# A hybrid decoder layer: retention's normed rows transposed by a DMA, the group norm's weights folded into the output weights, and the samples' key mask on ScalarE

## The edit

`rows_tr` on TensorE and `mixed_rows` on ScalarE are gone. SyncE issues a DMA transpose of `ro` straight into `MIXT`, chunks 4 to 7, and what reads those chunks or rewrites `ro` waits for its landing. The group norm's weights are multiplied once into chunks 4 to 7 of the output weights, by ScalarE in turn 2 of its loop. `key_mask` moves from GpSimd (one instruction over 1024 columns) to ScalarE (two of 512 columns).

```diff
 # SyncE
+            def mixed_rows(j):
+                t = ORDER[j]
+                n = rows(t)
+                w.wait_ge("dve_ro", j)
+                mixed_landed(w, j - 1)
+                e.dma_start_transpose(out=MIXT[:, 4:8, mcol(t):mcol(t) + n], in_=ro[:n, :]).then_inc(
+                    S["d_mx%d" % (j % 2)], 16)
...
             for i in range(3, NORD + 3):
+                if i - 2 <= NORD - 1:
+                    mixed_rows(i - 2)
                 if i >= 4:
                     store_x1(i - 3)
...
 # GpSimd
-            def key_mask(c):
-                w.wait_ge("pe_skv", c - 1)
-                w.wait_ge("pool_k", 1)
-                e.tensor_tensor(out=km[:64, c % 2, :, :, :],
-                                in0=kS[:64, :].rearrange("p (h e) -> p h e", h=8).unsqueeze(2).to_broadcast([64, 8, 2, 64]),
-                                in1=seqmask[:64, c, :].unsqueeze(1).unsqueeze(3).to_broadcast([64, 8, 2, 64]),
-                                op=ALU.mult).then_inc(S["pool_km"], 1)
...
 # TensorE
             def out_proj(j, cb):
-                w.wait_ge("act_mixt", j)
-                w.wait_ge("d_wout", 32)
+                mixed_landed(w, j)
+                w.wait_ge("act_wo", 1)
...
-            def rows_tr(j):
-                n = rows(ORDER[j])
-                w.wait_ge("dve_ro", j)
-                pr = pbf(0 if j == SIDX else 3).rearrange("p (k n) -> p k n", k=8)
-                for hp in range(4):
-                    ins = e.transpose(out=pr[:, hp, :n], in_=ro[:n, hp * 128:(hp + 1) * 128], identity=ident[:n, :n])
-                ins.then_inc(S["pe_rotr"], 1)
...
                     project(i, 2, 2, "pe_v")
-                    w.wait_ge("act_mixt", i - 2)
+                    w.wait_ge("act_sg", i - 1)
                     project(i, 3, 3, "pe_g")
...
-                w.wait_ge("act_sg", i)
-                rows_tr(i - 1)
...
 # ScalarE
-            def mixed_rows(j):
-                w.wait_ge("pe_rotr", j)
-                w.wait_ge("dve_par", 2)
+            def scale_wout():
+                w.wait_ge("d_wout", 32)
                 w.wait_ge("dve_par", 2)
                 for hp in range(4):
-                    ins = e.activation(out=MIXT[:, 4 + hp, mcol(t):mcol(t) + n],
-                                       in_=pbf(0 if j == SIDX else 3).rearrange("p (k n) -> p k n", k=8)[:, hp, :n],
-                                       func=AF.Copy,
+                    ins = e.activation(out=WOUT[:, 4 + hp, :], in_=WOUT[:, 4 + hp, :], func=AF.Copy,
                                        scale=rng[:, hp:hp + 1])
-                ins.then_inc(S["act_mixt"], 1)
+                ins.then_inc(S["act_wo"], 1)
+            def key_mask(c):
+                w.wait_ge("pe_skv", c - 1)
+                w.wait_ge("pool_k", 1)
+                for s2 in range(2):
+                    ins = e.activation(out=km[:64, c % 2, :, s2, :], in_=kS[:64, :].rearrange("p (h e) -> p h e", h=8),
+                                       func=AF.Copy, scale=seqmask[:64, c, s2:s2 + 1])
+                ins.then_inc(S["act_km"], 1)
...
                 if i - 1 != SIDX:
                     state_copy(i - 1)
-                if i >= 2:
-                    mixed_rows(i - 1)
+                if i == 2:
+                    scale_wout()
+                if i - SIDX < 8:
+                    key_mask(i - SIDX)
```

More of the change, by code:

```diff
@@ L157 @@
     "pe_tr1", "pe_h", "pe_c", "pe_b", "pe_q", "pe_k", "pe_v", "pe_g", "pe_qtr", "pe_ktr", "pe_sc", "pe_pv", "pe_kv",
-    "pe_rotr", "pe_skv", "pe_wo0", "pe_wo1", "pe_tr2", "pe_gate", "pe_up", "pe_dn0", "pe_dn1", "pe_dz", "pe_zs",
-    "act_sq1", "act_xs1", "act_hsb", "act_cacc", "act_csq", "act_Sbf", "act_sg", "act_QK", "act_mixt",
+    "pe_skv", "pe_wo0", "pe_wo1", "pe_tr2", "pe_gate", "pe_up", "pe_dn0", "pe_dn1", "pe_dz", "pe_zs",
+    "act_sq1", "act_xs1", "act_hsb", "act_cacc", "act_csq", "act_Sbf", "act_sg", "act_km", "act_QK", "act_wo",
     "act_sq2", "act_xs2", "act_gu", "act_silu", "act_ysq", "act_zsq",
@@ L164 @@
     "pool_head", "pool_r1", "pool_car", "pool_q", "pool_k", "pool_S", "pool_gn", "pool_cg",
-    "pool_r2", "pool_qz", "pool_kz", "pool_km", "pool_So", "pool_rf",
+    "pool_r2", "pool_qz", "pool_kz", "pool_So", "pool_rf",
 )
@@ L170 @@
     "d_wret", "d_wout", "d_s0bf", "d_s00", "d_s01",
-    "d_t20", "d_t21", "d_t22", "d_gu0", "d_gu1", "d_gu2", "d_wd", "d_gf",
+    "d_t20", "d_t21", "d_t22", "d_mx0", "d_mx1", "d_gu0", "d_gu1", "d_gu2", "d_wd", "d_gf",
     "o_x0", "o_x1", "o_x2", "o_x3", "o_y0", "o_y1", "o_y2", "o_y3", "d_xz", "d_gz", "d_pairs", "o_z0", "o_z1", "o_nrs0", "o_nrs1", "o_nc", "o_nrp",
@@ L414, in columns2_ready, with mixed_landed @@
                 w.wait_ge("dve_xt2", j - N2_DMA)
+        def mixed_landed(w, j):
+            for r in range(2):
+                if (j + r) // 2:
+                    w.wait_ge("d_mx%d" % r, 16 * ((j + r) // 2))
         def y_stored(w, j):
@@ L676, in pool_prog @@
             state_decay(0)
-            key_mask(0)
             q_sum(2)
@@ L696, in pool_prog @@
                     sample_decay(i - SIDX - 2)
-                if 0 <= i - SIDX < 8:
-                    key_mask(i - SIDX)
                 if i in (10, 12, 14):
@@ L710, in pool_prog @@
             rsqrt2(last)
-            w.wait_ge("pe_rotr", last)
+            mixed_landed(w, last)
             w.wait_ge("o_nrs0", 16 * 4)
@@ L879, in out_proj_samples @@
             def out_proj_samples():
-                w.wait_ge("act_mixt", SIDX)
-                w.wait_ge("d_wout", 32)
+                mixed_landed(w, SIDX)
+                w.wait_ge("act_wo", 1)
                 for kc in range(8):
@@ L910, in sample_products @@
             def sample_products(c):
-                w.wait_ge("pool_km", c + 1)
+                w.wait_ge("act_km", c + 1)
                 w.wait_ge("pool_kz", 1)
@@ L956, in pe_prog @@
             w.wait_ge("dve_rq", 3)
-            rows_tr(1)
             queries_keys_tr(3)
@@ L1005, in gate_up @@
                     w.wait_ge("dve_xt2", last - N2_DMA)
-                    w.wait_ge("act_mixt", last)
+                    w.wait_ge("act_sg", last)
                 w.wait_ge("dve_ht", gu_prev(k) + 1)
@@ L1029, in pe_prog @@
             norm2_tr(last - 1)
-            w.wait_ge("act_mixt", last - 1)
-            rows_tr(last)
             gate_up(4)
@@ L1162, in state_copy @@
                 e.copy(out=Sbf[64:128, :, 64:128], in_=S32[64:128, :, :]).then_inc(S["act_Sbf"], 1)
-            def mixed_rows(j):
-                t = ORDER[j]
-                n = rows(t)
-                w.wait_ge("pe_rotr", j)
+            def scale_wout():
+                w.wait_ge("d_wout", 32)
                 w.wait_ge("dve_par", 2)
                 for hp in range(4):
-                    ins = e.activation(out=MIXT[:, 4 + hp, mcol(t):mcol(t) + n],
-                                       in_=pbf(0 if j == SIDX else 3).rearrange("p (k n) -> p k n", k=8)[:, hp, :n],
-                                       func=AF.Copy,
+                    ins = e.activation(out=WOUT[:, 4 + hp, :], in_=WOUT[:, 4 + hp, :], func=AF.Copy,
                                        scale=rng[:, hp:hp + 1])
-                ins.then_inc(S["act_mixt"], 1)
+                ins.then_inc(S["act_wo"], 1)
[6 more added lines that the diff above has]
+                ins.then_inc(S["act_km"], 1)
             for i in range(1, NORD):
@@ L1221, in act_prog @@
             silu(3)
-            mixed_rows(last)
             silu(4)
@@ L1394, in normed_rows @@
                 w.wait_ge("pool_cg", j)
-                w.wait_ge("pe_rotr", j - 1)
+                mixed_landed(w, j - 1)
                 e.tensor_tensor(out=ro[:n, :].rearrange("p (h e) -> p h e", h=8),
```

## The program it belongs to

```python
def _layer(x, ...):
    xn = _rmsnorm(x, norm1_g)
    z = xn @ w_in                                   # conv gates, h, q, k, v, g
    conv_out = b_gate * conv                        # gated short convolution, 512 columns
    o, S_new = _retention(qh, kh, vh, ret_state, log_gamma)      # 8 heads of 64
    mu = jnp.mean(o, axis=-1, keepdims=True)
    var = jnp.mean(jnp.square(o - mu), axis=-1, keepdims=True)
    o = ((o - mu) * lax.rsqrt(var + GN_EPS)).reshape(N, L, RET_DIM) * ret_norm_g
    ret_out = (jax.nn.silu(g) * o).astype(x.dtype)               # the normed rows
    x = x + jnp.concatenate([conv_out, ret_out], axis=-1) @ w_out
    xn = _rmsnorm(x, norm2_g)
    x = x + (jax.nn.silu(xn @ w_gate) * (xn @ w_up)) @ w_down
```

## Where the time went without the edit

| | |
|---|---|
| time, median of 3 | 814.26 us (814.15 to 814.70) |
| profiled execution | 814.5 us, span of the slowest core 812.6 us |
| TensorE busy | 783.9 us, 96% of the span |
| VectorE, ScalarE, GpSimd busy | 352.3, 311.5, 197.0 us |
| chain that ended last | TensorE 85% |
| retention, 140 to 225 us | TensorE 82.3 of 85 us busy, GpSimd 67.0, VectorE 65.3, ScalarE 41.9 |
| retention, 225 to 290 us | TensorE 64.6 of 65 us busy, VectorE 48.6, ScalarE 38.4, GpSimd 36.5 |

### One profiled run, no edit

How to read it: one execution, slowest core, us unless ns; L and a number is a source line. 1 busy time by engine, 2 the same in 40 slices (tenths; PEclk the granted TensorE clock), 3 DMA queues, 4 the chain that set the end, 5 groups by cost and what they waited for, 6 DMA issues and landing times.

```text
span 812.6 us, 14018 instructions; the slowest of 8 cores (809.3 to 812.6 us)
## 1 busy us (share of the span) xinstructions
PE 783.9 (96%) x4948; PEld 422.2 (52%) x4948; DVE 352.3 (43%) x575; ACT 311.5 (38%) x630; POOL 197.0 (24%) x240
## 2 busy tenths in 40 slices
PE   3999999899999999999999999999999999999996
PEld 2786454455555454555555555555555544444444
DVE  4687667787787686422222222222222213322222
ACT  3487222455555566424344343434434111111111
POOL 5015116877865645200000101000000000000000
PEclk9999999999999999999999999999999999999999
DMA  8885957245656443155253342513120023233311
GB/s 176 164 253 127 190 88 134 72 148 143 166 136 136 123 127 79 53 166 101 52 93 64 68 88 53 104 27 53 27 42 11 3 79 105 113 121 105 121 59 65
DMA packets 38612, 81.95 MB, mean 101 GB/s; under 512 B 17088, under 2 KB 18880, under 8 KB 37776
## 3 DMA queue, kind: packets, MB, share of 16 engines
q1 hardware_dynamic: 29920, 53.12, 21.4%
q0 software_dynamic: 8400, 27.79, 20.3%
q10 hardware_dynamic: 224, 0.15, 0.1%
HBM read 85.70 MB, written 19.60 MB: 130 GB/s over the span
## 4 chain that ended last, share of the span: by engine, by line
PE 85%; issue 3%; DMA 3%; DVE 3%; ACT 2%; POOL 2%; DVEq 0%; SPq 0%; POOLq 0%; ACTq 0%
PE pb L1009 19%; PE pb L1013 19%; PE pb L1054 19%; PE pb L763 11%; PE pb L754 6%; PE pb L875 6%; DMA sb_X<-xp 2%; DMA sb_wd<-cwb 1%; POOL sb_gst L650 1%; PE pb L746 1%; ACT sb_gu L1146 1%; PE pb L1065 1%; PE pb L865 1%; DVE sb_ht L1347 1%; DVE sb_ht L1350 1%
## 5 line engine op out<-in xcount | busy, mean ns | idle before, releaser
L1009 PE MATMUL pb<-sb_xt,sb_gu 128*128 128x422 bf16 (+1 forms) x880 | 175.5, 342 | 1.4 <-DVE sb_wd L1415 1.4
L1013 PE MATMUL pb<-sb_xt,sb_gu 128*128 128x422 bf16 (+1 forms) x880 | 175.5, 342 | 0.0
L1486 DVE TENSOR_TENSOR sb_ht<-pb,sb_sgate 128x422 bf16<-128x422 f32 (+1 forms) x110 | 65.9, 599 | 248.5 <-PE pb L1013 243.9
L1054 PE MATMUL pb<-sb_wd,sb_ht 128*128 128x512 bf16 x704 | 152.1, 379 | 0.0
L1209 ACT ACTIVATE sb_sgate<-pb 128x422 f32<-128x422 f32 (+1 forms) x110 | 57.5, 523 | 181.9 <-PE pb L1009 181.9
L1009 PEld LDWEIGHTS pb<-sb_xt,sb_gu 128*128 128x128 bf16 x880 | 85.3, 97 | 73.0 <-issue 1.6
L1013 PEld LDWEIGHTS pb<-sb_xt,sb_gu 128*128 128x128 bf16 x880 | 85.4, 97 | 72.2
L763 PE MATMUL pb<-sb_ht,sb_xt 128*128 128x512 bf16 (+1 forms) x528 | 121.7, 383 | 0.7 <-DVE sb_X L1408 0.4
L1054 PEld LDWEIGHTS pb<-sb_wd,sb_ht 128*128 128x128 bf16 x704 | 68.9, 98 | 83.0
L754 PE MATMUL pb<-sb_xt,sb_wd 128*128 128x512 bf16 (+3 forms) x672 | 90.7, 294 | 2.3 <-DVE sb_xt L1261 2.3
L763 PEld LDWEIGHTS pb<-sb_ht,sb_xt 128*128 128x128 bf16 (+1 forms) x528 | 50.3, 99 | 56.4 <-issue 3.4
(11 more groups left out here) (133 smaller groups left out, 710.0 us busy)
## 6 DMA issues: line engine op xcount, KB each, us to landing
sb_X<-xp SPq DMA_DIRECT2D x32, 512.0 KB, 4.7
yp<-sb_X SPq DMA_DIRECT2D x32, 512.0 KB, 2.7
sb_gu<-gub POOLq DMA_DIRECT2D x22, 512.0 KB, 6.2
sb_X<-yp SPq DMA_DIRECT2D x16, 512.0 KB, 3.9
sb_wd<-wdb POOLq DMA_DIRECT2D x11, 512.0 KB, 8.2
sb_ht<-wretb POOLq DMA_DIRECT2D x4, 1024.0 KB, 23.7
sb_wd<-cwb POOLq DMA_DIRECT2D x12, 256.0 KB, 9.1
sb_wd<-srT SPq DMA_DIRECT2D x8, 256.0 KB, 3.0
```

The lines of the kernel that those rows point to most:

```text
L1009: ins = e.matmul(PB[bg][:, :c1 - c0], lhsT=GU[:, f % 3, kc, 0:128], rhs=XT[:, kc, c0:c1], start=(kc == 0), stop=(kc == 7))
L1013: ins = e.matmul(PB[bu][:, :c1 - c0], lhsT=GU[:, f % 3, kc, 128:256], rhs=XT[:, kc, c0:c1], start=(kc == 0), stop=(kc == 7))
L1054: ins = e.matmul(PB[bk][:n, :], lhsT=HT[:, f, mcol(t):mcol(t) + n], rhs=WD[:, f, cb * 512:(cb + 1) * 512], start=(f == 0), stop=(f == NFF ...
L1486: e.tensor_tensor(out=HT[:, f, c0:c1], in0=PB[gu_banks(k)[1]][:, :c1 - c0], in1=sgate[:, k % 2, :c1 - c0], op=ALU.mult).then_inc(S["dve_ht ...
```

## Timing with the edit

About level: a run takes 0.2% more time than it did.

The kernel after takes 815.75 us (815.14 to 817.52, 20 runs) against 814.26 us for the kernel before (20 runs): ratio 1.002, 95% interval 1.0013 to 1.0026. It is slower by 1.5 us. A few runs of the kernel before, beside the experiments, came out 2 to 8% longer, with a lower granted clock on a part of the cores, so the ratios are those of the other runs.

A forecast was written before the change was run, and what follows sets the result against it. The prediction took TensorE to bound the retention stage, from about 130 to 350 us, with a second loop almost as long. Its terms summed as 814.3 - 3.4 - 0.4 + 3.8 = 814.3 us, range 811.2 to 817.3 us.

The forecast's parts named there:

- no change: Whole kernel: time within 0.2% of the kernel before, chance 0.42; faster had 0.33, slower 0.25.
- The two opposing terms: Retention stage: gain of 3.4 us from transposes taken off TensorE, against 3.8 us delay from scaling output weights on ScalarE.
- The sum of 0: Whole kernel: 814.3 - 3.4 - 0.4 + 3.8 = 814.3 us, gains and delay cancelling.
- The delay of the squares: Second tile, ScalarE: scaling (4.6 us) and key mask (1.1 us) move squares from 142.94 to near 146.7 us, 3.8 us late.
- The key mask on ScalarE: Moved from GpSimd in place of scaled evictions: worth little either way; about 1.1 us within the squares' delay.
- The gain per tile: Retention stage, four transposes fewer on TensorE: 0.1 to 0.36 us per tile, about 0.24, over some 14 tiles: 3.4 us.
- the second loop: Retention stage: projection, VectorE, GpSimd's power, normed rows, residual; almost as long as TensorE's own, limiting the gain per tile.
- The last tile's transposes: Inside the feed-forward part: taking them off TensorE gives another 0.4 us.
- The DMA transpose is hidden: Between normed rows and the output projection that reads them: about 8 us available, so it should be hidden.

## Looking back

### Why the prediction was right or wrong

I predicted 814.3 us, in a range of 811.2 to 817.3 us, with "no change" as the likeliest case; the kernel takes 815.75 us, slower by 1.5 us (0.13% to 0.26%). The range held, and 1.5 us is 0.18%, just inside the 0.2% that I had called no change. The two opposing terms were of the right kind: a gain per tile against a delay from the scaling. The sum of 0 went with a gain sized 1.5 us too large (3.8 us with the last tile's, against 2.3 us), a delay sized 0.6 us too large and a fall of the clock of 1.1 us that it left out: 1.5 - 0.6 + 1.1 = 2.0 us. So part of the closeness is luck, as one error hid a part of the others.

The main cause of the outcome is the scaling of the output weights on ScalarE. Its four copies take 4.27 us and cannot start before the load lands, at 136.5 to 140.7 us over the cores, and ScalarE's later work, the squares of the second tile, is wanted at about 142 us. On the slowest core the squares start 3.9 us after the centring that feeds them (141.84 to 145.72 us). With the scaling left out, so that the output weights are used unscaled, and all else of the change kept, the kernel takes 811.3 us, 4.45 us less and 3.0 us under the kernel before. With the scaling alone put into the kernel before, it takes 2.0 us more than that kernel. The wait for the load without the copies costs nothing: that kernel takes 811.45 us. The Trainium skill, page "TensorE: Matmul & The Clock Gate", section "Architectural detail: the array is 16× 32×32, not 1× 128×128", says that ScalarE takes its queue strictly in order; the trace agrees, as the squares stood ready for 3.9 us behind scaling and mask.

- *The delay of the squares, put at 3.8 us, reaches the end almost whole.* Right in kind, and close in size: the distance from the first tile's sums of squares to the second's grew by 3.2 us, from 8.4 to 11.7 us in the median over the cores. The four copies took 4.27 us against my 4.6, and the mask 1.32 us against the 1.1 that the sum held.
- *TensorE's clock.* This was not in the sum. In the kernel before, TensorE stood 1.7 us for the normed rows at this place, made the four transposes, stood another 0.2 to 0.4 us and went on, and the clock fell on 2 of 8 cores. Now it stands once for the weights (3.1 us on the slowest core) and once, without a break, for the residual addition (2.6 us), and the clock fell on all 8 cores. The distance from the second tile to the third grew from 12.1 to 14.3 us in the median over the cores. Between the slowest cores it grew only from 13.7 to 14.8 us, as the slowest core of before had such a fall too. In the median over the cores of this one execution the way from the first tile to the seventeenth is 3.1 us longer, but its cores also reached the first tile 0.8 us earlier. Over all recorded runs of the kernel after, and 18 of the kernel before, the middle core is 1.7 us slower (812.3 against 810.6 us) and the slowest 1.5 us (813.9 against 812.4 us), so the 3.1 us is not the typical cost.
- *The key mask on ScalarE, worth little in itself, and 1.1 us within the delay.* Too low. With the mask back on GpSimd the kernel took 813.83 us, 1.9 us less. One mask costs 1.3 us, close to the term. But the second one stands behind the scaling and ahead of the squares, on the one path that was already late, and it carries the lower clock into the fourth tile's projection on more cores (8 with it, 3 without it).
- *The gain per tile, put at 0.24 us over 14 tiles, 3.4 us.* The measured gain over those turns is 2.2 us in the median over the cores, 2.3 us between the slowest cores. I read 0.36 us between the start of the transposes and the next projection as their price, and 0.14 us between the residual addition and that projection as a bit of slack. Both readings were wrong. Where TensorE never waits, the four transposes cost 0.22 us, which is just what each of the turns of tiles 3 to 9 gained (74.3 to 73.0 us for six). And the 0.14 us is no slack but the time of the handoff: in the kernel after, where TensorE waits for that addition, the projection again starts 0.15 us after it. So in several of the later turns the second loop was already as long as TensorE's own. Of the last eight turns on the slowest core of before, two of 12.6 us and one of 12.3 us came down to 12.1 us; the other five gained less than 0.1 us, or grew where a late DMA transpose was waited for. Taking the transposes away gave just 0.8 us over eight turns. With the first residual addition moved ahead of the normed rows on VectorE, those eight turns shrank by another 1.1 us and the kernel took 812.4 us.
- *The last tile's transposes, 0.4 us.* By the time they take where TensorE is busy, 0.22 us; from the seventeenth tile to the end both kernels show 482.4 us on their slowest core, so that no gain can be seen there.
- *The DMA transpose is hidden, with about 8 us to spare.* Right for all but one tile. It lands 2.7 us after its issue (median), and without the scaling the kernel with the DMA transposes is 3.0 us faster than before. But one landed only after 7.8 us on the slowest core; TensorE waited 0.35 to 0.67 us for it on seven of eight cores, and that turn grew by 0.3 to 0.6 us. This is part of the gain that is missing.

The sum as measured on the slowest cores is 3.2 + 1.1 - 2.3 = 2.0 us, less 0.6 us by which the slowest core of the profiled run of after reached this stage earlier: 1.4 us between the two spans.

What stays open: why, at the same stand of 2.4 us, the clock falls on some cores and not on others (on 10 of 16 in the two kernels without the scaling). The transposes on TensorE were not put back into that stand to see whether they would have held the clock.

### What to carry to other kernels

One-off work put on an engine that "has time" is priced by what stands behind it in that engine's queue at the moment its input lands, not by the engine's busy share: 4.27 us on an engine that is busy 38% of the span cost 4.45 us here, and 2.0 us in the kernel before, where less stood behind it. Before counting a gap between a releaser and its waiter as slack, look at how long that handoff takes where the waiter is surely bound by it; here 0.14 to 0.15 us was the handoff itself, and so nothing was left. And price a matmul-like instruction on a full TensorE by the distance between its neighbours' starts where nothing waits (0.22 us for four transposes), not where it may hide a wait (0.36 us).

### What the runs showed of the hardware

In the two kernels that leave the scaling out, TensorE stood 1.0 us for a DMA transpose and, some 2.6 us of work later, 2.4 us for the residual addition with no work in between. Its clock then fell to the lower level on 10 of 16 cores (13.5 us or more in the second distance, against 12.1). In the kernel before, stands of 0.8 and 1.7 us, then four transposes, then 0.2 to 0.4 us, were followed by a fall on 2 of 8. With the scaling alone in the kernel before, a stand of 2.9 to 3.9 us came first, and the clock fell on 8 of 8.

A fall costs about 1.7 us where it catches a projection that VectorE waits for: eight matmuls of 512 columns took 3.57 us instead of 1.89 us, and the distance was 13.8 us instead of 12.1 us. Other falls cost nothing in that distance: with the mask on GpSimd three cores whose fall was over before the projection show 12.1 us, and with the residual addition moved ahead all eight cores show 11.4 us, five of them with a fall.

A DMA transpose of 128 x 512 values from SBUF to SBUF landed 2.7 us after issue in the median (2.4 to 7.8 us), and held SyncE for 1.2 us in the median.
